# Reordering the front of a mixer kernel: modulation row in four column strips, per-k waits, position rows added by VectorE

## The chip, the cores and the metric

One core of a Trainium2 chip runs the program. Its engines are TensorE (PE), VectorE (DVE), ScalarE (ACT), GpSimd (POOL) and SyncE (SP, which here only issues DMAs). Each takes its instructions in the order in which they are written; they are tied to each other by semaphores. The metric is the device time of one execution in microseconds (us); lower is better.

## The reference

```python
x = x + pos_embed_2d(n)[None]                       # first 512 columns by row, last 512 by column
sh_x, sc_x, gt_x = modulation(c, w_mod, b_mod)      # silu(c) @ w_mod + b_mod, in three parts of 1024
sh_c, sc_c, gt_c = modulation(c_ctx, w_mod, b_mod)
hx = rmsnorm(x, g_pre) * (1 + sc_x) + sh_x          # x is 2048 x 1024
hc = rmsnorm(ctx, g_pre) * (1 + sc_c) + sh_c        # ctx is 256 x 1024
ux = hx @ w_in                                      # 2304 columns: 18 tiles of 128
vc_lru = hc @ w_in[:, :512]                         # 4 tiles of 128
# then three branches (RG-LRU in both directions, pooling, conformer conv), gates, an output
# product with w_out, and x + gt_x * rmsnorm(o, g_post)
```

All is float32. A product is made of three matmuls in the one-pass format of TensorE: each operand is split into a rounded high half and a low half (what the rounding left), and high x high, high x low and low x high are summed.

## The kernel before

The program has a front, a middle (the remaining tiles of the input projection, with the scans, the convolution and their loads between them) and a tail (the output product). The change touches the front alone: about the first 142 us.

**What the front does.** The 2304 positions come in five groups: group 0 is the context (2 row tiles of 128 x 1024), groups 1 to 4 are the four chunks of x (4 row tiles each). A group goes through these steps:

- SP loads its rows (`load_rows`), and for groups 1 to 4 the position rows of the chunk (`load_pos`, 1 MB into the one buffer `posr`).
- POOL adds the position rows to the left half of each tile (`add_rows`, L615); DVE adds the position columns, which are the same for each tile (`add_cols`, L1159), to the right half.
- ACT squares both halves and sums them (`squares`, L896); DVE adds the sums, ACT takes a root (`root`), DVE inverts it and scales the rows (`normalise`, L1164 to L1169).
- PE transposes the rows, 128 x 128 at a time (`transposes`, L1501), into four PSUM banks, one for each of the eight slices k of 128 columns in turn.
- For each k, ACT scales and shifts the slice by the modulation into one of four slots of `fbuf` (`modulate`, L913), POOL rounds it to the high half (`hi_group`, L602), DVE makes the low half (`lo_group`, L1177). The slot is free for k + 4 once both are done.
- PE multiplies it by a tile of `w_in` (a unit, `project`, 24 matmuls over the eight k). Group 0 has four units U0 to U3 with 256 columns; groups 1 to 4 have two each (unit 0 and 1 for group 1, to unit 6 and 7 for group 4), with 512 columns. A tile of `w_in` has its halves made by ACT (`w_hi`) and DVE (`w_lo`). ACT empties the bank of a unit into one of two slots of `ustage` (`evac`), and SP stores the slot to memory (`store_u`). The third evacuation and all later ones wait until the slot's last store has landed (`s_us`).

**The modulation.** `w_mod` comes in eight blocks `wm` of 1 MB. For each block PE runs eight matmuls with two columns of silu(c) and silu(c_ctx) held and 256 columns streamed (L1481), into two partitions of a PSUM bank. DVE copies these rows out (`mod_rows`), PE turns them into columns (L1489), and DVE makes scale and shift (`scales`). Group 0's `modulate` waits for them.

**What sets the order.** The order on each engine is written out by hand, and nothing moves at run time: what stands behind an instruction that waits, waits too. On PE, half of the transposes of the next group stand ahead of each unit, and a unit waits for all eight low halves of its group at its first matmul. On SP the loads stand in one row, and the stores of U0 to U3 come behind the last of them.

Of the kernel before, what the change touches and what calls it, by code (L numbers as in the profile page):

```python
# [4 lines left out]
P = 128  # L5
# [25 lines left out]
for _name, _w in (("c", 16), ("b_mod", 16), ("g_pre", 8), ("lru_ba", 8), ("lru_bx", 8), ("lam", 8),  # L31
                  ("conv_w", 16), ("conv_b", 4), ("pool_scale", 2), ("conf_dw_b", N_CONV),
                  ("ln_g", 2), ("ln_b", 2), ("pool_edge", 32)):
    PAR[_name] = _n
    _n += _w
# [68 lines left out]
def mixer_kernel(nc, x, ctx, par, w_mod, b_gate, g_post, w_in, gate_w, pool_w, conv_dw, conf_pw, w_out,  # L104
# [6 lines left out]
    with es:  # L111
# [47 lines left out]
        posr = a2.take("posr", [P, TPC, CH])  # L159
# [3 lines left out]
        mrow = a2.take("mrow", [2, 2 * D])  # L163
# [105 lines left out]
        s_wm = [sem(f"wmod_in{m}") for m in range(8)]  # L269
        s_mrow, s_modT = sem("mod_rows"), sem("mod_turned")  # L270
        s_cs, s_mod, s_sc, s_kl = sem("silu_c"), sem("mod_psum"), sem("scales_ready"), sem("lru_consts")
        s_xin = [sem(f"x_in{g}") for g in range(NCH + 1)]
        s_pr, s_pad, s_pcd = sem("posrow_in"), sem("posrow_added"), sem("poscol_added")
# [4 lines left out]
        s_wr, s_whi, s_wlo = [sem(f"w_raw_in{b}") for b in range(2)], sem("w_hi"), sem("w_lo")  # L278
# [137 lines left out]
        def _(sp):  # L416
# [7 lines left out]
            def load_pos(g):  # L424
                if g >= 2:
                    sp.wait_ge(s_pad, TPC * (g - 1))
                sp.dma_start(posr[:], pos_row[g - 1]).then_inc(s_pr, 16)

            def load_w(w):
                if w >= 2:  # L430
# [3 lines left out]
                sp.dma_start(w_raw(w), w_in[W_JOBS[w][0]]).then_inc(s_wr[w % 2], 16)  # L434
# [11 lines left out]
            for m in range(8):  # L446
# [17 lines left out]
            load_pos(3)  # L464
# [55 lines left out]
            for U in range(N_CU):  # L520
                store_u(U)
            for n in range(GATES_AFTER[-1] + 1):
                if n == 0:
                    load_pos(4)
# [72 lines left out]
        def _(pool):  # L597
# [12 lines left out]
            def add_rows(gi):  # L610
                pool.wait_ge(s_xin[gi], 16 * TPC)
                pool.wait_ge(s_pr, 16 * gi)
                for i in range(TPC):
                    r = rows(gi, i, 0, KD // 2)
                    g.tensor_tensor(out=r, in0=r, in1=slices(posr[:, i, :]), op=ALU.add).then_inc(s_pad, 1)  # L615

# [8 lines left out]

            first, second = range(0, KD // 2), range(KD // 2, KD)
            add_rows(1)
            hi_group(0)
            hi_group(1, first)
            add_rows(2)  # L630
            hi_group(1, second)
            add_rows(3)
            for gi in range(2, NCH + 1):
                hi_group(gi, first)
                if gi + 2 <= NCH:
                    add_rows(gi + 2)
                hi_group(gi, second)
# [227 lines left out]
        def _(act):  # L865
# [7 lines left out]
            def w_hi(w):  # L873
                act.wait_ge(s_wr[w % 2], 16 * (w // 2 + 1))
# [6 lines left out]
            def squares(gi):  # L881
                for i in range(GROUPS[gi][1]):
                    T = tiles_before(gi) + i
                    if gi == 0:
                        if i == 0:
                            act.wait_ge(s_xin[0], 16 * (CTX // P))
                    else:
                        act.wait_ge(s_pad, TPC * (gi - 1) + i + 1)
                        act.wait_ge(s_pcd, TPC * (gi - 1) + i + 1)
                    if T:  # L890
                        act.wait_ge(s_sq, T)
                        act.wait_ge(s_sqh, T)
                    if i == 0 and gi:
                        act.wait_ge(s_ssum, gi)
                    for h, done in ((0, s_sqh), (1, s_sq)):
                        a.activation(slices(junk[h][:]), rows(gi, i, 4 * h, 4 * h + 4), ACT.Square,  # L896
                                     accum_out=sq2[:, 2 * i + h:2 * i + h + 1]).then_inc(done, 1)
# [83 lines left out]
            squares(0)  # L981
            root(0)
            w_hi(1)
            squares(1)
            root(1)
            act.wait_ge(s_sc, 1)
            modulate(0)
            w_hi(2)
            modulate(1, first)
            evac(0)  # L990
            modulate(1, second)
            w_hi(3)
            squares(2)
            evac(1)
            root(2)
            evac(2)
            evac(3)
            for gi in range(1, NCH + 1):
                if gi < NCH:
                    modulate(gi + 1, first)  # L1000
                if gi + 2 <= NCH:
                    squares(gi + 2)
                    root(gi + 2)
                evac(N_CU + 2 * gi - 2)
                if gi < NCH:
                    modulate(gi + 1, second)
                if gi == NCH:
                    w_hi(4)
                evac(N_CU + 2 * gi - 1)

# [104 lines left out]
        def _(dve):  # L1115
# [11 lines left out]

            v.memset(epsc, EPS).then_inc(s_kl, 1)
# [25 lines left out]
            def add_cols(gi):  # L1154
                dve.wait_ge(s_xin[gi], 16 * TPC)
                dve.wait_ge(s_posc, 16)
                for i in range(TPC):
                    r = rows(gi, i, KD // 2, KD)
                    v.tensor_tensor(out=r, in0=r, in1=slices(posc[:]), op=ALU.add).then_inc(s_pcd, 1)  # L1159

# [582 lines left out]
```

## Time and profile before

| | us |
|---|---|
| median of 3 runs | 842.26 (840.31 to 844.33) |
| the profiled execution's own time | 844.24 |
| span of its trace, first to last instruction | 842.1 |
| mean granted TensorE clock over the span | 0.958 |

Busy: PE 91%, DVE 63%, ACT 53%, POOL 41% of the span. In the page's 40 slices of 21 us, PE is busy for 6, 5, 9, 6 and 8 tenths of the first five and for 9 tenths (90% or more) of nearly all of the middle.

How to read it: times in the rows are us from the span's start. A row of a timeline gives start, length, engine, line and operation, what it writes and reads, how many instructions it merges, and in brackets how long the engine stood idle before it and what ended that. A matmul's recorded length is longer than the distance to the next, since they overlap. Rows of waits and chains name the engine or the DMA that came last.

### The profile page before, as it was taken

To read this page: it belongs to the slowest core of one execution; us is meant where nothing else is said; L and a number is where in the kernel's file an instruction comes from. 1 tells how busy PE (TensorE), PEld (TensorE's weight loads), DVE (VectorE), ACT (ScalarE), POOL (GpSimd) and SP (SyncE) were. 2 spreads that over 40 slices of the span, in tenths; PEclk is the share of its full clock that TensorE was granted. 3 is DMA by queue.
4 is the path that set the end of the run, shared out by engine and by line. 5 is a ranking of instruction groups with operands and counts; after the bars stand their busy time and mean duration, and the time that the engine had idled before them with its cause. 6 is when DMAs were issued, how large, how long until landed. Compare 5 with 4: busy or idle time off the path is not lost.

```text
span 842.1 us, 9900 instructions
## 1 busy us (share of the span) xinstructions
PE 766.2 (91%) x3468; PEld 615.2 (73%) x3468; DVE 529.4 (63%) x749; ACT 448.1 (53%) x743; POOL 343.2 (41%) x373
## 2 busy tenths in 40 slices
PE   6596899899899896999987999799989999999997
PEld 2275687788678785888766887477767788888885
DVE  4389854638966789489958284755543556575622
ACT  4265751698856972887846675145423323444311
POOL 0258644365543653454543355333210125452521
PEclk9897899999999998999989999899999999999999
DMA  9995013334444354333543223435328676968532
GB/s 366 359 302 161 26 39 117 71 92 128 150 110 121 88 161 128 123 109 114 164 133 113 60 88 127 127 113 155 108 76 291 217 235 219 295 227 277 178 126 85
DMA packets 89217, 130.09 MB, mean 154 GB/s; under 512 B 22768, under 2 KB 54128, under 8 KB 87632
## 3 DMA queue, kind: packets, MB, share of 16 engines
q1 hardware_dynamic: 84800, 115.44, 42.5%
q0 software_dynamic: 4368, 14.03, 6.3%
q8 instruction: 27, 0.44, 0.2%
q14 instruction: 22, 0.18, 0.1%
HBM read 91.17 MB, written 38.27 MB: 154 GB/s over the span
## 4 chain that ended last, share of the span: by engine, by line
PE 60%; DVE 16%; ACT 6%; issue 5%; DMA 5%; POOL 4%; SPq 3%; DVEq 0%; ACTq 0%; POOLq 0%
PE bank L1473 19%; PE bank L1474 19%; PE bank L1475 19%; SPq L422 2%; DVE xc L1126 2%; DVE gacc L1126 2%; DVE xg L1159 1%; DVE Qb L1272 1%; DVE xg L1169 1%; DMA scratch_u<-ustage 1%; DVE Ib L1262 1%; DVE xTl L1177 1%; POOL spl L687 1%; DMA posc<-in_pos_col 1%; PE bank L1501 1%
## 5 line engine op out<-in xcount | busy, mean ns | idle before, releaser
L1473 PE MATMUL bank<-xTh,wh 128*128 128x512 f32 (+1 forms) x592 | 234.8, 397 | 7.9 <-DVE wl L1152 4.2
L1475 PE MATMUL bank<-xTh,wl 128*128 128x512 f32 (+1 forms) x592 | 232.0, 392 | 0.0
L1474 PE MATMUL bank<-xTl,wh 128*128 128x512 f32 x576 | 227.9, 396 | 0.0
L1473 PEld LDWEIGHTS bank<-xTh,wh 128*128 128x128 f32 x592 | 113.6, 192 | 32.1 <-DVE wl L1152 4.8
L1475 PEld LDWEIGHTS bank<-xTh,wl 128*128 128x128 f32 x592 | 113.2, 191 | 23.8
L1474 PEld LDWEIGHTS bank<-xTl,wh 128*128 128x128 f32 x576 | 110.7, 192 | 23.4 <-issue 0.5
L1473 PE MATMUL bank<-xTh 128*128 128x512 f32 (+1 forms) x272 | 105.4, 387 | 8.9 <-DVE ewl L1152 6.9
L1474 PE MATMUL bank<-xTl,xTh 128*128 128x512 f32 x256 | 99.6, 389 | 0.0
L1475 PE MATMUL bank<-xTh,xTl 128*128 128x512 f32 x256 | 99.6, 389 | 0.0
L929 ACT ACTIVATE ustage<-bank 128x512 f32<-128x512 f32 x56 | 33.1, 594 | 112.9 <-PE bank L1475 96.4
L602 POOL TENSOR_SCALAR sph<-xc 128x512 fp32r<-128x512 f32 (+1 forms) x36 | 26.6, 753 | 119.6 <-PE bank L1475 89.0
L1473 PEld LDWEIGHTS bank<-xTh 128*128 128x128 f32 x272 | 52.1, 192 | 19.4 <-DVE ewl L1152 7.1
L602 POOL TENSOR_SCALAR xTh<-yb 128x512 fp32r<-128x512 f32 x32 | 19.9, 621 | 105.9 <-DVE yb L1408 105.9
L1126 DVE SCALAR_TENSOR_TENSOR xc<-vbuf,prm,xc 128x512 f32<-128x512 f32 (+1 forms) x60 | 54.8, 913 | 2.1
L1475 PEld LDWEIGHTS bank<-xTh,xTl 128*128 128x128 f32 x256 | 48.0, 188 | 10.1
L1474 PEld LDWEIGHTS bank<-xTl,xTh 128*128 128x128 f32 x256 | 48.0, 188 | 9.9
L1108 ACT ACTIVATE sqj<-bank 128x512 f32<-128x512 f32 x32 | 18.8, 593 | 60.2 <-PE bank L1475 60.2
L697 POOL TENSOR_TENSOR Ib<-Ib,xc 128x512 f32<-128x512 f32 (+1 forms) x40 | 47.5, 1211 | 0.2
L687 POOL TENSOR_TENSOR spl<-xc,sph 128x512 fp32r<-128x512 f32 (+1 forms) x36 | 46.5, 1309 | 0.3
L602 POOL TENSOR_SCALAR xTh<-fbuf 128x512 fp32r<-128x512 f32 (+1 forms) x40 | 33.5, 858 | 32.3 <-ACT fbuf L913 32.1
L706 POOL TENSOR_TENSOR yrow<-yrow,Qb 128x512 f32<-128x512 f32 x16 | 28.8, 1803 | 40.5 <-DVE sml L1279 21.7
L1481 PE MATMUL bank<-wm,sml 128*2 128x256 f32 x128 | 31.1, 407 | 15.2 <-DMA wm<-in_w_mod 15.2
(188 smaller groups left out, 1476.4 us busy)
## 6 DMA issues: line engine op xcount, KB each, us to landing
scratch_u<-ustage SPq DMA_DIRECT2D x72, 256.0 KB, 3.2
wraw<-in_w_in SPq DMA_DIRECT2D x18, 512.0 KB, 4.4
wm<-in_w_mod SPq DMA_DIRECT2D x8, 1024.0 KB, 11.6
xg<-in_x SPq DMA_DIRECT2D x16, 512.0 KB, 8.9
yb<-scratch_y SPq DMA_DIRECT2D x32, 256.0 KB, 3.9
gb<-scratch_u SPq DMA_DIRECT2D x32, 256.0 KB, 5.1
xres<-in_x SPq DMA_DIRECT2D x16, 512.0 KB, 4.8
out<-tout SPq DMA_DIRECT2D x15, 512.0 KB, 3.0
```

The costliest lines, as they stand in the source:

```text
L422: sp.dma_start(rows(g, i, 0, KD), src[i * P:(i + 1) * P, :].rearrange("p (k j) -> p k j", j=P)).then_inc(s_xin[g], 16)
L602: return g.tensor_scalar(dst, src, 1.0, 1.0, ALU.mult, ALU.mult)
L687: g.tensor_tensor(out=spl[:, d, 0:n], in0=xc_piece(c), in1=sph[:, d, 0:n].bitcast(f32), op=ALU.subtract).then_inc(s_sl, 1)
L697: g.tensor_tensor(out=I, in0=I, in1=xc_piece(c), op=ALU.mult).then_inc(s_ix, 1)
L706: g.tensor_tensor(out=yc, in0=yc, in1=Qb[:, d, :], op=ALU.add).then_inc(s_ya, 1)
L929: ins = a.activation(ustage[:, U % U_SLOTS, :], pu[U][:], ACT.Copy)
L1108: a.activation(sqj[:, h * CH:(h + 1) * CH], ob[m % 4][h][:], ACT.Square, accum_out=ss2[:, h:h + 1]).then_inc(s_osq, 1)
L1126: return v.scalar_tensor_tensor(out=out, in0=in0, scalar=sc, in1=in1, op0=op0, op1=op1)
L1473: mm(out, wh_, xh_, start=first, stop=False)
L1474: mm(out, wh_, xl_, start=False, stop=False)
L1475: return mm(out, wl_, xh_, start=False, stop=last)
L1481: ins = mm(bank[4 + m // 2][0:2, (m % 2) * 256:(m % 2) * 256 + 256], cs[:, 2 * k:2 * k + 2], wm[:, m, k, :], start=(k == 0), stop=(k == KD ...
```

## The change

- **Modulation row.** silu(c) is padded with zeros to 32 columns (`csw`), and slice k of a block goes to partitions 32 (k mod 4) and up of the bank: four column strips, each summed over two k. DVE copies all 128 partitions, and the turn is a matmul with a small constant `sel` that adds the strips up. The turn of block pair m - 1 stands behind the products of pair m.
- **Loads.** All of `w_mod` comes ahead of x. The fourth tile of `w_in` no longer waits for anything, `posr` has two buffers, and the position rows of group 3 come ahead of the rows of group 4.
- **Adds.** DVE adds the position rows too; POOL only rounds.
- **Squares by halves.** ACT squares the right halves of a group's tiles first, as DVE adds the columns, and the left halves later.
- **PE order.** The transposes of a group stand together, behind both units of the group before. U0 and units 0, 2, 4 and 6 wait for the low half of each k just ahead of its matmuls.
- **ACT and DVE order** follow, as below.

ACT around the modulation of group 1 (`fbuf` is written by `modulate`, `ustage` by `evac`; `u_stored0` is the landing of the store of U0). Before:

```order
L902 ACTIVATE sml<-sml 128x4 [waits square_sums]
L913 ACTIVATE fbuf<-bank,sml 128x256 [waits transposed,scales_ready]
L913 ACTIVATE fbuf<-bank,sml 128x256 [waits transposed] x3
L913 ACTIVATE fbuf<-bank,sml 128x256 [waits hT_lo,hT_hi,transposed] x4
L879 ACTIVATE xTh<-ewraw 128x8x128 [waits mod_psum,w_raw_in0]
L913 ACTIVATE fbuf<-bank,sml 128x512 [waits hT_lo,hT_hi,transposed] x4
L922 ACTIVATE ustage<-bank 128x256 [waits unit_done]
L913 ACTIVATE fbuf<-bank,sml 128x512 [waits hT_lo,hT_hi,transposed] x4
```

The same place now:

```order
L875 ACTIVATE bank,sml<-xg 128x512 [waits squares,square_sums,poscol_added] x4
L901 ACTIVATE ustage<-bank 128x256 [waits unit_done]
L862 ACTIVATE xTh<-ewraw 128x8x128 [waits mod_psum,w_raw_in3]
L875 ACTIVATE bank,sml<-xg 128x512 [waits squares_half,square_sums,posrow_added] x4
L901 ACTIVATE ustage<-bank 128x256 [waits unit_done]
L881 ACTIVATE sml<-sml 128x4 [waits square_sums]
L901 ACTIVATE ustage<-bank 128x256 [waits u_stored0,unit_done]
L892 ACTIVATE fbuf<-bank,sml 128x512 [waits hT_lo,hT_hi,transposed] x4
L901 ACTIVATE ustage<-bank 128x256 [waits u_stored1,unit_done]
L892 ACTIVATE fbuf<-bank,sml 128x512 [waits hT_lo,hT_hi,transposed] x4
```

The third and fourth evacuation, which wait for stores, moved from behind the modulation of group 1 to ahead of its two halves.

SP from the rows of group 3 on. Before:

```order
L422 DMA xg<-in_x 128x8x128 x4
L434 DMA ewraw<-in_w_in 128x1024 [waits w_lo]
L422 DMA xg<-in_x 128x8x128 x4
L427 DMA posr<-in_pos_row 128x2048 [waits posrow_added]
L478 DMA scratch_uc<-ustage 128x256 [waits unit_evacuated] x4
L427 DMA posr<-in_pos_row 128x2048 [waits posrow_added]
L478 DMA scratch_u<-ustage 128x512 [waits unit_evacuated] x6
```

The same place now:

```order
L424 DMA xg<-in_x 128x8x128 x4
L429 DMA posr_66<-in_pos_row 128x2048 [waits posrow_added]
L424 DMA xg<-in_x 128x8x128 x4
L479 DMA scratch_uc<-ustage 128x256 [waits unit_evacuated] x4
L429 DMA posr_65<-in_pos_row 128x2048 [waits posrow_added]
L479 DMA scratch_u<-ustage 128x512 [waits unit_evacuated] x6
```

One position load more stands ahead of the last four row loads; the stores are behind them as before.

DVE from the low halves of group 1 to the scaling of group 2. Before:

```order
L1177 TENSOR_TENSOR xTl<-fbuf,xTh 128x512 [waits hT_hi] x4
L1159 TENSOR_TENSOR xg<-xg,posc 128x4x128 [waits poscol_in,x_in2]
L1159 TENSOR_TENSOR xg<-xg,posc 128x4x128 x3
L1177 TENSOR_TENSOR xTl<-fbuf,xTh 128x512 [waits hT_hi] x4
L1152 TENSOR_TENSOR ewl<-ewraw,xTh 128x1024 [waits w_hi]
L1164 TENSOR_TENSOR sml<-sml 128x4 [waits squares]
```

The same place now:

```order
L1170 TENSOR_TENSOR xTl<-fbuf,xTh 128x512 [waits hT_hi] x4
L1145 TENSOR_TENSOR xg<-xg,posc 128x4x128 [waits poscol_in,x_in2]
L1145 TENSOR_TENSOR xg<-xg,posc 128x4x128 x3
L1170 TENSOR_TENSOR xTl<-fbuf,xTh 128x512 [waits hT_hi] x4
L1151 TENSOR_TENSOR xg<-xg,posr_65 128x4x128 [waits posrow_in0]
L1151 TENSOR_TENSOR xg<-xg,posr_65 128x4x128 x3
L1145 TENSOR_TENSOR xg<-xg,posc 128x4x128 [waits poscol_in,x_in3]
L1145 TENSOR_TENSOR xg<-xg,posc 128x4x128 x3
L1157 TENSOR_TENSOR sml<-sml 128x4 [waits squares_half,squares]
```

Eight adds now stand between the low halves of a group and the scaling of the next; before, the columns of group 3 stood behind that scaling and the rows were POOL's.

The diff, without declarations and what the rows above show:

```diff
@@ SP
+                if g >= 3:
+                    sp.wait_ge(s_pad, TPC * (g - 2))
+                sp.dma_start(posr[g % 2][:], pos_row[g - 1]).then_inc(s_pr[g % 2], 16)
...
-                if m == 3:
+                if m == 5:
                     load_w(1)
-                if m == 5:
-                    load_rows(1)
-                    load_pos(1)
-                    sp.dma_start(posc[:], pos_col).then_inc(s_posc, 16)
             load_w(2)
+            sp.dma_start(posc[:], pos_col).then_inc(s_posc, 16)
+            load_rows(1)
+            load_pos(1)
+            load_w(3)
             load_rows(2)
             load_pos(2)
             load_rows(3)
-            load_w(3)
+            load_pos(3)
             load_rows(4)
-            load_pos(3)
@@ ACT
             for gi in range(1, NCH + 1):
+                evac(N_CU + 2 * gi - 2)
+                if gi + 2 <= NCH:
+                    squares(gi + 2, 1, range(TPC))
                 if gi < NCH:
-                    modulate(gi + 1, first)
...
+                    modulate(gi + 1)
+                else:
                     w_hi(4)
                 evac(N_CU + 2 * gi - 1)
+                if gi + 2 <= NCH:
+                    squares(gi + 2, 0, range(TPC))
+                    root(gi + 2)
@@ DVE
+            v.tensor_copy(csw[:, :, 0:2], cs.rearrange("p (k s) -> p k s", s=2)).then_inc(s_csw, 1)
...
             w_lo(0)
             normalise(0)
             w_lo(1)
+            mod_rows(range(4))
+            scales()
+            w_lo(2)
+            lo_group(0, first)
+            add_cols(1, range(0, 2))
+            lo_group(0, second)
+            add_cols(1, range(2, 4))
+            add_rows(1)
+            w_lo(3)
+            normalise(1)
...
             for gi in range(2, NCH + 1):
                 lo_group(gi, first)
                 if gi < NCH:
-                    normalise(gi + 1)
+                    add_rows(gi + 1)
+                lo_group(gi, second)
                 if gi + 2 <= NCH:
                     add_cols(gi + 2)
-                lo_group(gi, second)
+                if gi < NCH:
+                    normalise(gi + 1)
@@ PE
+                    strip = slice(32 * (k % 4), 32 * (k % 4) + 32)
+                    ins = mm(bank[4 + m // 2][strip, (m % 2) * 256:(m % 2) * 256 + 256], csw[:, k, :], wm[:, m, k, :],
+                             start=(k < 4), stop=(k >= 4))
...
+            for m in range(4):
+                mod_product(2 * m)
+                mod_product(2 * m + 1)
+                if m:
+                    mod_turn(m - 1)
+            mod_turn(3)
...
+                    if low_from is not None:
+                        pe.wait_ge(s_hl, low_from + k + 1)
...
             transposes(0)
-            transposes(1, first)
...
+            transposes(1)
             for gi in range(1, NCH + 1):
+                unit(2 * gi - 2)
+                unit(2 * gi - 1)
                 if gi < NCH:
-                    transposes(gi + 1, first)
-                unit(2 * gi - 2)
-                if gi < NCH:
-                    transposes(gi + 1, second)
-                unit(2 * gi - 1)
+                    transposes(gi + 1)
```

## Rows read from the trace of the kernel before

**Rows 1.** The page: the chain that ended last, share by engine.
```profile
PE 60%; DVE 16%; ACT 6%; issue 5%; DMA 5%; POOL 4%; SPq 3%; DVEq 0%; ACTq 0%; POOLq 0%
```

**Rows 2.** Timeline of PE in the front: start us, us, instruction, idle before.
```profile
6.52 22.72 PE L1481 MATMUL bank<-wm,sml 128*2 128x256 f32 x96 [6.52 <-DMA wm<-in_w_mod]
...
37.88 8.43 PE L1481 MATMUL bank<-wm,sml 128*2 128x256 f32 x32 [8.65 <-DMA wm<-in_w_mod]
...
79.45 1.97 PE L1501 MATMUL bank<-ident,xg 128*128 128x128 f32 x16 [1.50 <-DVE xg L1169]
...
99.93 0.76 PE L1473 MATMUL bank<-xTh,wh 128*128 128x512 f32 x1 [3.71 <-issue]
...
141.73 0.50 PE L1473 MATMUL bank<-xTh,wh 128*128 128x512 f32 x1 [0.97 <-DVE wl L1152]
```

**Rows 3.** Windows: us, busy by engine (x), PEclk, DMA share, GB/s.
```profile
14.00:17.80 3.80, 3.80 (x18) 1.36 (x17) 0.83 (x3) 3.00 (x7) 0.00 (x0) 1.00 1.00 417
...
49.60:55.00 5.40, 4.78 (x24) 3.78 (x24) 4.03 (x9) 5.25 (x10) 4.13 (x8) 0.68 1.10 288
...
65.60:72.40 6.80, 0.00 (x0) 0.00 (x0) 6.80 (x8) 3.68 (x13) 5.60 (x6) 0.68 0.67 206
72.40:77.90 5.50, 5.44 (x24) 5.19 (x24) 5.10 (x6) 0.57 (x2) 5.50 (x4) 0.50 0.07 24
...
95.00:110.00 15.00, 11.29 (x53) 9.37 (x52) 11.57 (x18) 10.14 (x24) 4.12 (x5) 0.77 0.07 25
```

**Rows 4.** Timeline of SP's queue: second tile of w_in; from group 4's rows on.
```profile
4.98 0.49 SPq L434 DMA_DIRECT2D wraw<-in_w_in  x1
...
55.05 7.01 SPq L422 DMA_DIRECT2D xg<-in_x  x4
66.09 0.33 SPq L427 DMA_DIRECT2D posr<-in_pos_row  x1
66.47 12.25 SPq L478 DMA_DIRECT2D scratch_uc<-ustage  x4
```

**Rows 5.** DMAs by window of issue: count, KB, us to landing; last, all stores of U0-U3.
```profile
wraw<-in_w_in SPq DMA_DIRECT2D x1, 512.0 KB, 14.0
...
xg<-in_x SPq DMA_DIRECT2D x1, 512.0 KB, 7.4
...
scratch_uc<-ustage SPq DMA_DIRECT2D x1, 128.0 KB, 5.1
...
DMA to landing us min/median/max: 1.7/2.3/5.1
```

**Rows 6.** Timeline of ACT in the front: modulations and evacuations.
```profile
49.59 4.17 ACT L913 ACTIVATE fbuf<-bank,sml 128x256 f32<-128x256 f32 x8 [6.00 <-DVE sml L1194]
...
54.60 2.78 ACT L913 ACTIVATE fbuf<-bank,sml 128x512 f32<-128x512 f32 x4
58.22 0.39 ACT L922 ACTIVATE ustage<-bank 128x256 f32<-128x256 f32 x1 [0.84 <-PE bank L1475]
...
108.78 2.79 ACT L913 ACTIVATE fbuf<-bank,sml 128x512 f32<-128x512 f32 x4
...
135.35 0.60 ACT L929 ACTIVATE ustage<-bank 128x512 f32<-128x512 f32 x1 [4.84 <-PE bank L1475]
```

**Rows 7.** Timeline of DVE in the front: adds, low halves, one scaling.
```profile
61.42 6.21 DVE L1159 TENSOR_TENSOR xg<-xg,posc 128x512 f32<-128x512 f32 x4
...
79.31 2.90 DVE L1159 TENSOR_TENSOR xg<-xg,posc 128x512 f32<-128x512 f32 x4
...
96.94 6.54 DVE L1177 TENSOR_TENSOR xTl<-fbuf,xTh 128x512 fp32r<-128x512 f32 x8
106.49 0.17 DVE L1164 TENSOR_TENSOR sml<-sml 128x4 f32<-128x4 f32 x1 [3.01 <-ACT bank L896]
...
107.24 2.74 DVE L1169 TENSOR_SCALAR xg<-xg,sml 128x1024 f32<-128x1024 f32 x4
110.50 3.72 DVE L1177 TENSOR_TENSOR xTl<-fbuf,xTh 128x512 fp32r<-128x512 f32 x4 [0.51 <-POOL xTh L602]
```

More of the change, by code:

```diff
@@ L158, in mixer_kernel @@
         ewl = a2.take("ewl", [P, 2, KD, P], f32r)
-        posr = a2.take("posr", [P, TPC, CH])
+        posr = [a2.take(f"posr{b}", [P, TPC, CH]) for b in range(2)]
         posc = a2.take("posc", [P, CH])
@@ L162, in mixer_kernel @@
         ident = a2.take("ident", [P, P])
-        mrow = a2.take("mrow", [2, 2 * D])
+        mrow = a2.take("mrow", [P, 2 * D])
+        csw = a2.take("csw", [P, KD, 32])
         a3 = Area(r0, end)
@@ L272, in mixer_kernel @@
         s_xin = [sem(f"x_in{g}") for g in range(NCH + 1)]
-        s_pr, s_pad, s_pcd = sem("posrow_in"), sem("posrow_added"), sem("poscol_added")
+        s_pr, s_pad, s_pcd = [sem(f"posrow_in{b}") for b in range(2)], sem("posrow_added"), sem("poscol_added")
         s_sqh, s_ssum, s_el = sem("squares_half"), sem("square_sums"), sem("exp_lam")
@@ L608, in _ @@
                             pattern=[[-1, P]], channel_multiplier=1).then_inc(s_id, 1)
[L610 to L615, printed above, removed]
             def hi_group(gi, ks=range(KD)):
@@ L624, in hi_group @@
                     round_hi(xTh[:, k, a:b], fbuf[:, idx % 4, 0:b - a]).then_inc(s_hh, 1)
[L626 to L637, printed above, removed]
+            for gi in range(NCH + 1):
+                hi_group(gi)
             pool.wait_ge(s_hl, 8 * (NCH + 1))
@@ L879, in w_hi, with squares @@
                 a.activation(W_JOBS[w][1][0], w_raw(w), ACT.Copy).then_inc(s_whi, 1)
-            def squares(gi):
-                for i in range(GROUPS[gi][1]):
+            def squares(gi, h, tiles):
+                for i in tiles:
                     T = tiles_before(gi) + i
+                    done = s_sq if h else s_sqh
                     if gi == 0:
-                        if i == 0:
-                            act.wait_ge(s_xin[0], 16 * (CTX // P))
-                    else:
-                        act.wait_ge(s_pad, TPC * (gi - 1) + i + 1)
-                        act.wait_ge(s_pcd, TPC * (gi - 1) + i + 1)
+                        act.wait_ge(s_xin[0], 16 * (CTX // P))
+                    else:
+                        act.wait_ge(s_pcd if h else s_pad, TPC * (gi - 1) + i + 1)
+                        act.wait_ge(s_ssum, gi)
                     if T:
[L891 to L897, printed above, removed]
+                        act.wait_ge(done, T)
+                    a.activation(slices(junk[h][:]), rows(gi, i, 4 * h, 4 * h + 4), ACT.Square,
+                                 accum_out=sq2[:, 2 * i + h:2 * i + h + 1]).then_inc(done, 1)
             def root(gi):
@@ L1152, in w_lo, with add_cols, add_rows @@
                 v.tensor_tensor(out=l, in0=w_raw(w), in1=h.bitcast(f32), op=ALU.subtract).then_inc(s_wlo, 1)
-            def add_cols(gi):
+            def add_cols(gi, tiles=range(TPC)):
                 dve.wait_ge(s_xin[gi], 16 * TPC)
                 dve.wait_ge(s_posc, 16)
-                for i in range(TPC):
+                for i in tiles:
                     r = rows(gi, i, KD // 2, KD)
                     v.tensor_tensor(out=r, in0=r, in1=slices(posc[:]), op=ALU.add).then_inc(s_pcd, 1)
+            def add_rows(gi):
+                dve.wait_ge(s_pr[gi % 2], 16 * ((gi + 1) // 2))
+                for i in range(TPC):
+                    r = rows(gi, i, 0, KD // 2)
+                    v.tensor_tensor(out=r, in0=r, in1=slices(posr[gi % 2][:, i, :]), op=ALU.add).then_inc(s_pad, 1)
             def normalise(gi):
@@ L1543, in gates @@
                 ins.then_inc(s_pg, 1)
-            first, second = range(0, KD // 2), range(KD // 2, KD)
             transposes(0)
-            transposes(1, first)
             pe.wait_ge(s_sc, 1)
-            pe.wait_ge(s_hl, 8)
             for U in range(N_CU):
```

94 lines of the change are left out of this document (41 added, 53 removed).

## The prediction, made before the changed kernel ran

> **What bounds the kernel now.** I read the chain first: PE carries 60% of it, DVE 16%, DMA 5% [rows 1]. Then the timeline of PE, for where PE itself stands idle. In the middle it hardly does, so a shift of the front's end should pass through one for one. In the front it waits for `w_mod` until 6.5 and again for 8.65 us, then from 65.6 to 72.4 and from 96.2 to 99.9, and unit 8, the first of the middle, starts at 141.73 [rows 2, 3]. The windows add the clock: behind each such gap PE has half its clock (1.2 GHz of 2.4), as from 72.4 to 77.9 [rows 3]. Third the queue of SP and the landings, fourth ACT and DVE.
>
> The reader is to see three things there. SP issues the rows of group 4 until 62.06 because the queue is full, and only then comes to the stores [rows 4]. The first store of the context units needed 5.1 us to land, the quickest 1.7 [rows 5]: it was issued 0.4 us behind 1 MB of position rows [rows 4]. So a store waits for what was issued before it. And before the change this hurt nobody, as the modulation of group 1 (54.60) was not behind an evacuation that needs it [rows 6].
>
> **The change: where everything is held.** On ACT the evacuation of U2 now stands ahead of the modulation of group 1, and it waits until the store of U0 has landed. That store is issued behind all row loads, of which it needs none. Queued behind the evacuation on ACT are the modulation of groups 1 to 4 and the squares of groups 2 to 4. POOL's roundings wait for the modulation, DVE for the roundings, with the adds and scalings of the later groups behind them, and PE for the low halves, with all projections behind.
>
> When does it land? The last tile of group 4 was issued at about 60.3 (a fourth of 7.01 before 62.06 [rows 4]) and landed 7.4 later, at 67.7 [rows 5]. The bytes up to there are the same, plus the 1 MB of position rows of group 3 that is now ahead: 1.05 MB at 417 GB/s [rows 3] is 2.5 us. So the rows land at 70.2, SP is free for the store at 64.6, and the store lands behind the rows, at about 71.0. From below: if it could overtake, 64.6 + 1.7 = 66.3. From above: the extra MB at 288 GB/s (3.6) and 1.7 for the store, 73.0. I take 71.0, since the 5.1 us of the first store is the nearest row.
>
> The Trainium skill (DMA: Bandwidth & Descriptors, Queues, rings and completion order) says that each DMA engine takes the descriptors of its ring in order, though completion is not in order for an issuing engine as a whole. By that rule the store could be ahead of the last rows on single DMA engines, but not land as a whole much before them: the lower end of 66.3 would fall away, and with it the first rival below. The 5.1 us agree [rows 5].
>
> **What this hides.** The modulation row before: 96 matmul records for six blocks in 22.72 us, 3.79 a block [rows 2]. In four strips a block can cost between a fourth of it, 0.95, and all of it. The first turn on PE waits for a copy on DVE that stands behind the low half of the second tile of `w_in`. This tile landed at 4.98 + 14.0 = 19.0 [rows 4, 5], now behind 2 MB more, at 24.0; with two halves (128x1024, twice a 0.7 pass each) and the copy, PE goes on at about 27.5. At full price the last four blocks end at 42.7, with 2 us for the clock at 44.7; from the last product to the first modulation it took 49.59 - 46.31 = 3.3 [rows 2, 6], so 48. Group 0 and the adds of group 1 need 5.4 (eight modulations in 4.17 and the last halves), 8 adds at 0.72 and a scaling of 3.5: group 1 is scaled at 63 at the latest. At the low price the last block ends at 27.5 + 3.8 = 31.3 and group 1 would be scaled at 49.3; its rows and positions, 3.1 MB behind `w_mod`, hold it up to some 54 (an estimate: they land at about 41, 10 us after the last block, and then come adds, squares and scaling). Both are before 71.0. So neither the strips nor the per-k waits of U0 have a term in the sum: 0 at either price, as the store covers them. The per-tile adds and the squares by halves before 71 are covered too.
>
> **From 71.0 on,** with durations where POOL adds nothing beside them: four adds 2.9 (beside POOL's adds 6.2, the upper end; POOL now only rounds); four low halves behind finished roundings 3.3 (half of 6.54); a scaling from the sum of squares on, 106.49 to 109.98, 3.5; from a first modulation (108.78) to the fourth low half (110.50 + 3.72) 5.4 [rows 6, 7]; four transposes 0.7 with the step to ACT (1.97 for 16 [rows 2], an estimate); three matmuls of the last k 0.7; a unit 5.4 (from 135.35 to 0.97 before 141.73 [rows 2, 6]).
>
> - Group 1: evacuation 0.4 [rows 6], modulation from 71.4. Low halves to 76.8, columns of group 2 to 79.7, low halves to 83.0. PE ends unit 0 at 83.7 and unit 1 at 89.1. But DVE adds the rows of group 2 (85.9) and the columns of group 3 (88.8) and scales group 2 (92.3). PE waits 3.2 us.
> - Group 2, from 92.3: 0.7 + 5.4 + rows of group 3 2.9 + 3.3, then DVE 2.9 + 3.5: 111.0. PE: 0.7 + 5.4 + 2.9 + 3.3 + 0.7 + 5.4 = 18.4: 110.7. DVE is late by 0.3.
> - Group 3: PE 18.4, to 129.4; the scaling of group 4 is done at 126.8.
> - Group 4, no adds: 0.7 + 5.4 + four more at 0.93 (3.72 / 4) + 0.7: unit 6 ends at 139.9.
> - Unit 8 starts 6.4 later (before: 141.73 - 135.35): 146.3, against 141.73. That is +4.6.
>
> The steady price is plain in this: before, PE did the next transposes ahead of each unit, and now in groups 2 to 4 the first matmul waits for transpose, modulation, rounding and low half, and in groups 2 and 3 also for four adds. Nothing covers this, since PE has no other work in the front.
>
> **The clock.** Behind the idle 3.71 us before 99.93 the window 95 to 110 has a mean of 0.77 [rows 2, 3]: 15 x 0.23 / 0.5 = 6.9 us at half clock, of which some 5.3 in unit 2, which cost 2.6. Group 1 starts cold too, but DVE's 3.2 us cover it. In each of groups 2, 3 and 4 PE now does transposes, pauses, starts k by k and in two of them pauses again. The nearest row is the window 49.60 to 55.00, where PE does transposes and short pauses and the clock has a mean of 0.68 [rows 3]. Each group can lose 0 to 2.6, so 0 to 7.8 in all, and I take 4, the middle.
>
> **Sum.** 842.1 + 4.6 + 4.0 = 850.7 of span. The execution's own time is 2.14 above its span, so 852.8 against 844.24: +8.6. The median of the runs is 842.26, so 850.9 predicted. A measurement of this kernel can tell about 0.5%, 4.2 us, from no change.
>
> **The rivals.**
>
> 1. The hold is short or absent, and the change is faster. The mechanism: the store of U0 lands well ahead of the row loads, because the queue serves it between them. Then group 1's modulation starts as soon as it is scaled, at about 54 with cheap strips; everything behind moves up by 17 us: 834. It decides at a landing of 71.0 - 8.6 = 62.4: earlier than that, the change gains. Against it: SP's issue itself comes at 64.6 [rows 4], and 5.1 us to land [rows 5]. 10%.
> 2. The hold is there but the chain behind it is shorter: the store at 66.3 to 69, or no clock lost. 842.3 + 4.6 - 4.7 + 4 = 846 in the one case, 847 in the other, both together 842. For it: in groups 2 and 3 the roundings of the second half are done while DVE adds, so that DVE is never late for them, and PE is dense from there to the end of the next unit. 22%.
> 3. Each of groups 2 to 4 loses a clock period in full, and the delay of one is the idle time of the next: 842.3 + 4.6 + 7.8 = 854.7, up to 858 if adds take 1.0 instead of 0.72. For it: the windows at 0.68 and 0.77. Against it: of each group's 18.4 us PE is at work without a pause for the last 9 (low halves that are there already, 3.3, and a unit, 5.4). 18%.
> 4. The forecast, 847 to 854: 50%.
>
> Faster by over 0.5%: rival 1 and a sliver of 2, 0.12. Within 0.5%: most of rival 2, 0.20. Slower: the forecast and rival 3, 0.68. The range 840 to 858 leaves out rival 1 and the far ends; the forecast's own is 847 to 854.
>
> **What would show each step.** ACT: the evacuation of U2 (the third of 128x256) at about 71, its releaser the DMA of scratch_uc, and the first 128x512 modulation at 71 to 72. PE: an idle stretch that ends at about 74 with the first matmul of unit 0. The scaling of group 1 done before 63, that is 8 us or more ahead of its modulation. DVE: four adds in 2.9 us, and scalings of groups 2 and 3 at about 89 and 107. Unit 8 at 146 to 152. Half clock somewhere in each group. From unit 8 on, both traces the same distance apart to the end.
>
> Wrong would be: a third evacuation before 62; a first modulation of group 1 directly behind its scaling; or a distance between the traces that changes in the middle, which no row here announces.

## The result, and the profile after

The changed kernel takes 851.94 us (median of 4 runs, 850.40 to 853.38) against 842.40 of the kernel before: a ratio of 1.0107, with a 95% interval of 1.0088 to 1.0127. It is slower by 9.5 us; 850.9 was predicted. Its profiled execution (850.40, span 848.2) was the quickest of its runs, and that of before (844.24) lies at the upper end of its (840.31 to 844.33), so the two spans lie only 6.1 us apart. Of all executions below, one ran slow, the profiled one of own_slots (953.84 us at a mean granted clock of 0.752), so that the ratios leave it out and this kernel's trace is read from its second label, own_slots_2.

The page of the changed kernel, busy time by engine and the chain that ended last, share by engine:

```profile
PE 757.1 (89%) x3484; PEld 612.1 (72%) x3484; DVE 525.3 (62%) x767; ACT 450.5 (53%) x743; POOL 317.5 (37%) x357
...
PE 59%; DVE 14%; SPq 8%; ACT 5%; POOL 5%; DMA 4%; issue 4%; DVEq 0%; ACTq 0%; POOLq 0%
```

The share of SP's queue (SPq) has gone from 3% to 8% [rows 1]: the chain now runs through SP's issues, where the store of U0 stands behind the row loads. ACT shows the wait itself (start, length, instruction, idle before):

```profile
54.53 0.30 ACT L881 ACTIVATE sml<-sml 128x4 f32<-128x4 f32 x1
71.94 0.38 ACT L901 ACTIVATE ustage<-bank 128x256 f32<-128x256 f32 x1 [17.11 <-DMA scratch_uc<-ustage]
72.22 2.78 ACT L892 ACTIVATE fbuf<-bank,sml 128x512 f32<-128x512 f32 x4
```

ACT stands idle for 17.11 us until the store has landed, and the modulation of group 1 starts at 72.22, where it was 54.60 [rows 6]. SP's queue in the same kernel, from the rows of group 3 on:

```profile
46.52 10.61 SPq L424 DMA_DIRECT2D xg<-in_x  x4
57.17 1.44 SPq L429 DMA_DIRECT2D posr<-in_pos_row  x1
58.65 7.58 SPq L424 DMA_DIRECT2D xg<-in_x  x4
66.28 9.34 SPq L479 DMA_DIRECT2D scratch_uc<-ustage  x4
```

The store is issued at 66.28, directly behind the rows of group 4. Its landing, in the DMAs issued from 66 to 68 (count, KB, us to landing):

```profile
xg<-in_x SPq DMA_DIRECT2D x1, 512.0 KB, 7.0
scratch_uc<-ustage SPq DMA_DIRECT2D x1, 128.0 KB, 5.6
```

DVE, from the scaling of group 1 to that of group 2:

```profile
55.08 2.74 DVE L1162 TENSOR_SCALAR xg<-xg,sml 128x1024 f32<-128x1024 f32 x4
73.72 0.69 DVE L1170 TENSOR_TENSOR xTl<-fbuf,xTh 128x512 fp32r<-128x512 f32 x1 [15.90 <-POOL xTh L602]
74.92 3.12 DVE L1170 TENSOR_TENSOR xTl<-fbuf,xTh 128x512 fp32r<-128x512 f32 x3 [0.51 <-POOL xTh L602]
77.96 3.73 DVE L1145 TENSOR_TENSOR xg<-xg,posc 128x512 f32<-128x512 f32 x4
81.61 2.49 DVE L1170 TENSOR_TENSOR xTl<-fbuf,xTh 128x512 fp32r<-128x512 f32 x4
84.02 2.49 DVE L1151 TENSOR_TENSOR xg<-xg,posr 128x512 f32<-128x512 f32 x4
86.43 2.49 DVE L1145 TENSOR_TENSOR xg<-xg,posc 128x512 f32<-128x512 f32 x4
88.83 0.16 DVE L1157 TENSOR_TENSOR sml<-sml 128x4 f32<-128x4 f32 x1
```

Group 1 was scaled at 57.8 and lay there for 14 us. From 73.72 on DVE is the chain, with one pause of 0.51 us up to the sum at 88.83. PE, from the transposes that waited to the first unit of the middle:

```profile
73.04 3.67 PE L1507 MATMUL bank<-ident,xg 128*128 128x128 f32 x16 [13.20 <-ACT fbuf L892]
...
82.35 0.50 PE L1471 MATMUL bank<-xTh,wh 128*128 128x512 f32 x1 [1.84 <-DVE xTl L1170]
...
92.37 4.19 PE L1507 MATMUL bank<-ident,xg 128*128 128x128 f32 x32 [1.57 <-DVE xg L1162]
...
103.20 0.79 PE L1471 MATMUL bank<-xTh,wh 128*128 128x512 f32 x1 [3.29 <-DVE xTl L1170]
...
112.85 4.13 PE L1507 MATMUL bank<-ident,xg 128*128 128x128 f32 x32
...
123.62 0.80 PE L1471 MATMUL bank<-xTh,wh 128*128 128x512 f32 x1 [3.28 <-DVE xTl L1170]
...
133.31 4.13 PE L1507 MATMUL bank<-ident,xg 128*128 128x128 f32 x32
...
150.89 0.50 PE L1471 MATMUL bank<-xTh,wh 128*128 128x512 f32 x1 [0.92 <-DVE wl L1138]
```

Unit 8 starts at 150.89 against 141.73 [rows 2], 9.2 us later, close to the 9.5 us of the medians. The rest of the program is the same; in the profiled executions it took 697.3 us after the change and 700.4 before.

### The profile page after: what moved, and what is told of

It is laid out like the page before. It is cut to its first block, busy times and chain, and to the rows that moved or that the text cites. A ratio compares the mean times of both kernels' runs of the same rounds, so it can differ in the third digit from the quotient of the medians.

```text
span 848.2 us, 9931 instructions
## 1 busy us (share of the span) xinstructions
PE 757.1 (89%) x3484; PEld 612.1 (72%) x3484; DVE 525.3 (62%) x767; ACT 450.5 (53%) x743; POOL 317.5 (37%) x357
## 4 chain that ended last, share of the span: by engine, by line
PE 59%; DVE 14%; SPq 8%; ACT 5%; POOL 5%; DMA 4%; issue 4%; DVEq 0%; ACTq 0%; POOLq 0%
PE bank L1471 19%; PE bank L1472 19%; PE bank L1473 19%; SPq L424 6%; DVE xc L1108 3%; DVE xTl L1170 2%; DVE Qb L1270 2%; DVE xg L1151 1%; DVE Ib L1260 1%; DVE gacc L1108 1%; DMA vbuf<-scratch_u 1%; POOL spl L670 1%; POOL xTh L602 1%; SPq L429 1%; POOL yrow L689 1%
## 5 line engine op out<-in xcount | busy, mean ns | idle before, releaser
L1471 PE MATMUL bank<-xTh,wh 128*128 128x512 f32 (+1 forms) x592 | 237.2, 401 | 14.0 <-DVE xTl L1170 8.4
L602 POOL TENSOR_SCALAR sph<-xc 128x512 fp32r<-128x512 f32 (+1 forms) x36 | 25.7, 728 | 118.3 <-PE bank L1473 88.0
L1471 PEld LDWEIGHTS bank<-xTh 128*128 128x128 f32 x272 | 51.1, 188 | 11.8 <-issue 1.8
L1170 DVE TENSOR_TENSOR xTl<-fbuf,xTh 128x512 fp32r<-128x512 f32 x32 | 26.3, 874 | 31.1 <-POOL xTh L602 31.1
L1108 DVE SCALAR_TENSOR_TENSOR Qb<-Qb,bank 128x512 f32<-128x512 f32 (+1 forms) x40 | 24.3, 630 | 32.0 <-ACT bank L935 32.0
```

Source lines behind the costliest of these rows:

```text
L602: return g.tensor_scalar(dst, src, 1.0, 1.0, ALU.mult, ALU.mult)
L1108: return v.scalar_tensor_tensor(out=out, in0=in0, scalar=sc, in1=in1, op0=op0, op1=op1)
L1170: v.tensor_tensor(out=low_place(gi, k), in0=fbuf[:, idx % 4, 0:b - a], in1=xTh[:, k, a:b].bitcast(f32), op=ALU.subtract).then_inc(s_hl, 1)
L1471: mm(out, wh_, xh_, start=first, stop=False)
```

## The experiments

For each kernel the time is the median, and the ratio is to the kernel before, whose median in the three groups of runs was 842.24, 842.58 and 842.18. None leaves out any computation. From each trace I read three numbers: the first modulation of group 1 on ACT (`fbuf` 128x512), the start of unit 8 on PE (its first matmul, which waits for `wl`), and the span.

| kernel | modulation 1 | unit 8 | between | unit 8 to the end |
|---|---|---|---|---|
| before | 54.60 | 141.73 | 87.1 | 700.4 |
| after | 72.22 | 150.89 | 78.7 | 697.3 |
| own_slots_2 | 58.27 | 138.99 | 80.7 | 699.3 |
| early_stores | 63.16 | 142.39 | 79.2 | 699.0 |
| nostrips | 72.62 | 152.10 | 79.5 | 700.2 |
| own_nostrips | 66.35 | 146.72 | 80.4 | 701.2 |
| evac_late | 59.29 | 149.18 | 89.9 | 698.3 |
| own_pool_adds | 62.57 | 145.89 | 83.3 | 699.2 |
| interleaved | 56.70 | 137.21 | 80.5 | 698.3 |
| turn_early | 69.83 | 149.17 | 79.3 | 698.8 |
| own_turn_early | 54.49 | 134.65 | 80.2 | 700.8 |
| interleaved_early | 54.59 | 134.97 | 80.4 | 699.3 |

The last column is 699 with 2 us to either side, whatever the front does: what a front gives or takes reaches the end. The column before it is 79 to 81 where the loop over the groups is that of the change; evac_late has that loop too, but its wait lies behind the modulation and so inside this column.

**The hold, taken away by memory.** Each context unit is emptied into a slot of its own, so that no evacuation waits for a store.

```diff
+        cstage = a2.take("cstage", [P, N_CU, CTX])
...
-                if U >= U_SLOTS:
+                if U >= N_CU:
                     act.wait_ge(s_us[U % U_SLOTS], 16 * (U // U_SLOTS))
...
-                    ins = a.activation(ustage[:, U % U_SLOTS, 0:CTX], pu[U][:, 0:CTX], ACT.Copy)
+                    ins = a.activation(cstage[:, U, :], pu[U][:, 0:CTX], ACT.Copy)
```

> The changed kernel, but U0 to U3 are evacuated into four slots of their own, so the third and fourth evacuation wait for no store. Theory (the wait for the store of U0, from 54.8 to 71.9 us, holds the modulation of group 1): that modulation starts at 58 instead of 72.2, right behind its scaling, and everything behind moves up by 14 us, less what the rows of groups 3 and 4 (landed at 66 and 73) hold back: 838, ratio to before 0.995, to the changed kernel 0.984. Rival (the chain behind is the cause, and the wait was only covering a later one, for instance for the rows of groups 2 to 4): not under 848.

840.23 us, 0.9956 (0.9932 to 0.9979), against a forecast of 838 and a rival that wanted 848 or more. The same kernel under its second label:

> Own slots for U0 to U3 again, for a trace at an undisturbed clock, since the first one has 0.75 from end to end. Theory: first 128x512 modulation at 58 to 59 (72.2 in the changed kernel), unit 8 at 137 to 139 (150.9), 838 to 841 again.

839.86 us, 0.9967 (0.9950 to 0.9985). Its ACT:

```profile
54.43 0.36 ACT L902 ACTIVATE cstage<-bank 128x256 f32<-128x256 f32 x1
58.27 2.12 ACT L893 ACTIVATE fbuf<-bank,sml 128x512 f32<-128x512 f32 x3 [3.48 <-PE bank L1508]
```

The third evacuation waits for nothing, and the modulation only for the transposes. The hold is worth 851.94 - 839.86 = 12.1 us (11.8 by the ratios); without it the change is faster than before by 0.3 to 0.4%.

**The hold, shortened by order.** Two slots as in the change, but SP issues the stores of U0 and U1 behind the rows of group 3, ahead of the third position rows and group 4.

```diff
             load_rows(3)
+            store_u(0)
+            store_u(1)
             load_pos(3)
             load_rows(4)
```

> The changed kernel with its two slots, but SP issues the stores of U0 and U1 behind the rows of group 3, ahead of the position rows of group 3 and the rows of group 4. Theory (a store lands when what was issued before it has landed): issued at 57.3, with some 7 us queued ahead of it, it lands at 64.5 instead of 71.9, the modulation of group 1 starts at 65, all behind 7 us earlier: 844.5. Rival (a store pays its own time wherever it stands in the queue, and landed late because ScalarE or TensorE was): lands by 60, 840; or the rows of group 4, now later, come last: 851.

841.68 us, 0.9989 (0.9968 to 1.0010). Its ACT:

```profile
62.88 0.38 ACT L904 ACTIVATE ustage<-bank 128x256 f32<-128x256 f32 x1 [8.24 <-DMA scratch_uc<-ustage]
```

SP issued the store at 57.74 and it landed 5.1 us later, at 62.8. The forecast of 64.5 and 844.5 us gained too little, and the rival's landing by 60 did not come. The wait ends 9.1 us earlier than in the changed kernel, and unit 8 starts 8.5 us earlier; with slots of their own the modulation started 14.0 us earlier and unit 8 11.9. Two different edits of the same wait give back nearly what they take off it, so the hold is shown as the cause.

**The evacuations behind the modulation.** The evacuations of U2 and U3 stand behind `root(2)`.

```diff
             root(1)
-            evac(2)
             modulate(1, first)
-            evac(3)
             modulate(1, second)
...
             root(2)
+            evac(2)
+            evac(3)
```

> The changed kernel, but the evacuations of U2 and U3 stand behind the modulation of group 1 and the root of group 2 on ScalarE, as in the kernel before. The store of U0 lands at 72 as now. Theory: only unit 0 waits for it, for its bank; it starts at 72.5 with all eight low halves there and runs dense, unit 1 ends at 83.5, and group 2, whose adds and squares were done meanwhile, is transposed then instead of at 92.4: 9 us gained, 843. Rival (what matters is when the store lands, wherever the evacuation stands): 851.

851.11 us, 1.0090 (1.0060 to 1.0120): my theory (843) missed, and the rival's number came. The modulation starts at 59.29, but now something else waits. ACT, then PE, of this kernel:

```profile
76.10 0.30 ACT L881 ACTIVATE sml<-sml 128x4 f32<-128x4 f32 x1 [1.06 <-DVE sml L1157]
76.31 0.64 ACT L901 ACTIVATE ustage<-bank 128x256 f32<-128x256 f32 x2
```

```profile
76.77 0.76 PE L1471 MATMUL bank<-xTh,wh 128*128 128x512 f32 x1 [13.98 <-issue]
```

The root waits for DVE's sum of group 2, the evacuation stands behind the root, and unit 0 starts 0.5 us behind it, as it writes the bank that U2's evacuation frees. PE was held for 13.98 us. It was not the store that held it:

```profile
64.53 12.96 SPq L479 DMA_DIRECT2D scratch_uc<-ustage  x4
```

The store of U0 was issued at 64.53 and landed 5.4 us later, at 70.0, which is 6.3 us before the evacuation. So the rival had the number but not the reason. Moving the waiting instruction back past another that waits gained nothing.

**The strips.** All eight products of a block go to one strip of 32 partitions, and the turn reads only those.

```diff
-                    strip = slice(32 * (k % 4), 32 * (k % 4) + 32)
+                    strip = slice(0, 32)
...
-                             start=(k < 4), stop=(k >= 4))
+                             start=(k == 0), stop=(k == KD - 1))
```

> The changed kernel with one column strip of 32 for all eight slices in place of four strips. Theory: the products of a block cost 3.8 us again instead of 1.9, the last block ends about 8 us later, group 1 is scaled at 66 instead of 58, still ahead of the store at 71.9: no change, 852 within 2 us. Rival (the strips carry a part of the time in the changed kernel): 856 to 860.

855.00 us, 1.0144 (1.0106 to 1.0182): above the forecast of 852 within 2, and below the rival's 856. Unit 8 starts 1.2 us later than with strips, and the evacuation at 72.34 instead of 71.94, released by the same store. The time is 3 us above the change's, but the intervals overlap: 0 to 3 us, not told apart. Both edits together:

> Both edits at once: slots of their own and one strip. Theory: with the wait for the store gone, the modulation row is on the path, so the strips are worth what they could not show before: group 1 is scaled at 66, 8 us later than with four strips, 846. Rival (with the wait gone the rows of groups 1 and 2 are what comes last): the same as with four strips and own slots, 838.

847.88 us, 1.0063 (1.0040 to 1.0085), where 846 was forecast, and unit 8 at 146.72 against 138.99: without the hold the strips are worth 7.7 us. With it the store covers nearly all of them.

**The front ahead of the hold, made quicker.** PE waited 7.3 us for DVE's first copy of the modulation row, which stood behind the low half of the second `w_in` tile. The first two copies now come ahead of it. First with the hold in place:

```diff
             normalise(0)
+            mod_rows(range(2))
             w_lo(1)
-            mod_rows(range(4))
+            mod_rows(range(2, 4))
```

> The changed kernel with two slots as it is, and on DVE the first two copies of the modulation row ahead of the low half of the second w_in tile. If the wait for the store of U0 covers all that comes before it, this gives nothing: 851 to 853, with the third evacuation at about 72 as before and group 1 scaled by 52, 6 us earlier than 57.8. If the front's computation has a share in the price, 846 to 848.

851.28 us, 1.0120 (1.0096 to 1.0144): no gain. DVE of this kernel scales group 1 from 50.72 on, 4.4 us earlier than without the edit. ACT waits longer instead. First DVE, then ACT:

```profile
50.72 2.74 DVE L1162 TENSOR_SCALAR xg<-xg,sml 128x1024 f32<-128x1024 f32 x4
```

```profile
69.55 0.38 ACT L901 ACTIVATE ustage<-bank 128x256 f32<-128x256 f32 x1 [19.07 <-DMA scratch_uc<-ustage]
```

The landing is 2.4 us earlier here: SP came to the store at 63.95 instead of 66.28. I take that for scatter between executions and not for the edit, as with the same loads ahead SP came to it at 63.62 in own_slots_2 and at 64.53 in evac_late; why it scatters is not known. The same edit with own slots:

> Own slots for U0 to U3, and on DVE the first two copies of the modulation row now stand ahead of the low half of the second w_in tile. With the hold gone the front should again be bound by this chain: in the run with own slots alone PE waited 7.27 us for that copy until 26.6 and the last block of w_mod came late, group 0 was modulated at 40.6 and group 1 at 58.3. Theory: the wait goes to the landing of the fifth block; group 0 modulated at 34 to 36, but the rows and position rows of group 1 land at about 41, so group 1 is modulated at 52 to 54 and unit 8 starts 4 to 6 us earlier: 834 to 836. Rival: the landings or DVE's adds set the start of group 1 (DVE has no idle time from 40.5 to 52), gain under 2: 838 to 840.

836.92 us, 0.9937 (0.9920 to 0.9954). PE of this kernel:

```profile
20.47 1.05 PE L1489 MATMUL bank<-prm,mrow 128*128 128x2 f32 x8 [0.32 <-DVE mrow L1178]
...
27.53 1.93 PE L1482 MATMUL bank<-wm,csw 128*32 128x256 f32 x16 [1.92 <-DMA wm<-in_w_mod]
```

The wait for DVE is gone and the landing of `w_mod` is the next bound. The modulation starts 3.8 us earlier than with own slots alone, unit 8 4.3 earlier. The forecast was 834 to 836, so it is short by about 1. This kernel beats both, before by 0.6%.

**The adds back on POOL.** Own slots, the position rows added by POOL where it did before.

```diff
@@ POOL
+            hi_group(1, first)
+            add_rows(2)
+            hi_group(1, second)
+            add_rows(3)
@@ DVE
-            add_rows(1)
...
-                if gi < NCH:
-                    add_rows(gi + 1)
```

> Own slots, with the position rows added by GpSimd again (two buffers kept), in the order of the kernel before. Theory (GpSimd's adds take 1.7 us each and make VectorE's adds beside them twice as long, 6.2 instead of 2.9 for four): group 1 is scaled 2 to 3 us later and group 2 too, 842 to 844. Rival (VectorE is what comes last between the low halves of a group, so 3.7 us off it in groups 2 and 3 is a gain): 834 to 836.

846.07 us, 1.0052 (1.0035 to 1.0069), worse than the theory by 2 and against the rival. DVE of this kernel, while POOL adds:

```profile
69.02 6.13 DVE L1163 TENSOR_TENSOR xg<-xg,posc 128x512 f32<-128x512 f32 x4
75.07 4.82 DVE L1182 TENSOR_TENSOR xTl<-fbuf,xTh 128x512 fp32r<-128x512 f32 x4
79.82 5.77 DVE L1163 TENSOR_TENSOR xg<-xg,posc 128x512 f32<-128x512 f32 x4
```

With the adds on DVE (own_slots_2) the same three take 3.72, 2.48 and 2.48. They lose 8.0 us, while DVE is spared four adds (2.48) in this stretch. Moving the adds from POOL to DVE is a gain of 6.2 us (846.07 - 839.86), though it fills the busier engine.

**PE's order.** Own slots, half of the transposes of the next group between the units of groups 2 and 3 again, the adds one group ahead, and the scaling right behind the low halves. ACT's order changes too: it does all eight squares of the next group between the two halves of a modulation. The cut shows PE's part.

```diff
             for gi in range(2, NCH + 1):
                 unit(2 * gi - 2)
+                if gi < NCH:
+                    transposes(gi + 1, first)
                 unit(2 * gi - 1)
                 if gi < NCH:
-                    transposes(gi + 1)
+                    transposes(gi + 1, second)
```

> Own slots, and from group 2 on the order is made so that PE need not wait for a chain: the adds of a group are one group ahead on VectorE (ahead of the low halves, not between them), the scaling comes right behind the low halves, and half of the next transposes stand between the two units of a group. Theory (the steady price of the changed order is transpose, modulation, rounding and low half ahead of the first matmul of each group, and adds between): groups 3 and 4 take about 15 to 17 us each instead of 20.4: 831 to 834. Rival (VectorE, busy 12 to 15 us in each group, is the bound in any order): 838 to 841, as with own slots alone.

839.91 us, 0.9964 (0.9947 to 0.9981): the rival's number (the theory said 831 to 834), and 80.5 us in the loop, where own_slots_2 has 80.7. DVE, then ACT, of this kernel in group 2:

```profile
88.29 0.69 DVE L1172 TENSOR_TENSOR xTl<-fbuf,xTh 128x512 fp32r<-128x512 f32 x1 [3.20 <-POOL xTh L603]
89.49 2.71 DVE L1172 TENSOR_TENSOR xTl<-fbuf,xTh 128x512 fp32r<-128x512 f32 x3 [0.51 <-POOL xTh L603]
...
92.85 2.74 DVE L1164 TENSOR_SCALAR xg<-xg,sml 128x1024 f32<-128x1024 f32 x4
```

```profile
86.31 0.58 ACT L909 ACTIVATE ustage<-bank 128x512 f32<-128x512 f32 x1
86.79 2.78 ACT L893 ACTIVATE fbuf<-bank,sml 128x512 f32<-128x512 f32 x4
```

DVE stands idle 3.20 us, and the next scaling is late by as much. What it waits for is ACT: from 80.04 to 86.79 ACT does the squares of group 3 and an evacuation without a pause, and only then the second half of the modulation. So a wait moved from PE to DVE, and ACT's new order made it. The run shows that this order of three engines together gains nothing; what PE's order is worth alone it does not show. With the early turn added:

> Own slots, half of the transposes between the units of groups 3 and 4 and the adds one group ahead, and the first two copies of the modulation row ahead of the low half of the second w_in tile. Theory: the same gain as with own slots alone, 4 to 6 us on 839.9: 834 to 836. Rival: no gain over 839.9, as DVE's adds in the middle of the front are one group ahead and wait for their rows (group 3 lands at about 60, group 4 at about 70), so an earlier group 1 only waits longer there.

836.62 us, 0.9929 (0.9911 to 0.9947), the same as own_turn_early: the gain is again that of the start alone.

## Why the prediction was right

- **The hold: right, and shown; its time in part by luck.** Landing predicted at 71.0, measured 71.9. The reason given, 5.1 us from the issue at 64.6, makes 69.7; the 71.0 is 6.4 us behind that issue and 0.8 behind the rows, and no row gives either. Measured were an issue at 66.28, 1.7 later, and 5.6 us to land: two errors of opposite sign. The last row tile was issued at 64.53 and took 7.0 us, so it landed at 71.5 and the store 0.4 us behind it. The store did not overtake the rows here; in own_slots_2 the two landed within 0.2 us of each other, the store first.
- **What it hides: right in its conclusion.** Group 1 was scaled at 57.8, between 54 and 63; the per-block cost was 1.82 to 1.94 in this trace, between 0.95 and 3.79. PE went on at 26.7 (predicted 27.5). In one strip group 1 was scaled at 65.6 (own_nostrips) and 66.1 (nostrips), so "63 at the latest" was too early, though still before the landing. turn_early shows zero for 4.4 us, nostrips 0 to 3 for the whole of the strips: the "0 at either price" was a little too sure at the upper one.
- **DVE's chain: right in sum, its terms off in both directions.** To the fourth low half it took 5.8 us (5.4 predicted), four adds beside POOL's roundings 3.7 (2.9), four low halves behind finished roundings 2.49 (3.3), adds alone 2.49 (2.9). The sums of groups 2 and 3 came at 88.8 and 107.3, predicted 88.8 (from which the scaling starts) and 107.
- **The period of a group and the clock.** From transposes to transposes it took 20.5 us twice, predicted 18.4 and a share of 4 for the clock. The first part, up to the fifth k (92.37 to 103.20), was 10.8 instead of 0.7 + 5.4 + 2.9 = 9.0; 0.7 of it is the fifth low half, which the prediction has in its next term. The second was 9.65 instead of 9.4; at PE's full pace its 36 matmuls are 8.1 (5.4 for 24), so about 1.5 went to the clock. The windows of the changed kernel over the second part of groups 2 and 3 (us, busy by engine, PEclk, DMA share, GB/s) agree: 9.6 x 0.15 / 0.5 = 2.9 us at half clock, which cost half of that.

```profile
103.20:112.80 9.60, 9.60 (x36) 7.83 (x37) 7.16 (x13) 3.90 (x12) 0.00 (x0) 0.85 0.07 27
...
123.60:133.30 9.70, 9.68 (x36) 7.86 (x37) 4.77 (x9) 1.40 (x4) 0.00 (x0) 0.85 0.07 27
```

  In group 4 the granted clock was 1.00 throughout (133.30 to 145.00), so of the 0 to 2.6 us allowed for each of three groups two took 1.5 and one nothing. So the clock took 3 us rather than 4, the adds beside the roundings took 1.6, and the shorter low halves gave some back. Unit 8 was predicted at 146.3 + 4.0 = 150.3 and came at 150.89. Part of that agreement is two errors of opposite sign.
- **"The steady price is plain in this": as a cause of the loss this step failed.** I charged the 4.6 us to PE's new order. But from the modulation of group 1 to unit 8 the new loop takes 79 to 81 us and the old one 87.1, and the table's own_slots_2 is faster than before although its modulation starts 3.7 us later. The price is there between the groups, and is won back at the two ends. The first modulations of groups 2, 3 and 4 on ACT, before and then in the changed kernel:

```profile
80.14 2.79 ACT L913 ACTIVATE fbuf<-bank,sml 128x512 f32<-128x512 f32 x4 [1.77 <-PE bank L1501]
...
97.73 3.00 ACT L913 ACTIVATE fbuf<-bank,sml 128x512 f32<-128x512 f32 x4 [2.98 <-DVE xTl L1177]
...
115.99 2.78 ACT L913 ACTIVATE fbuf<-bank,sml 128x512 f32<-128x512 f32 x4
```

```profile
93.07 3.45 ACT L892 ACTIVATE fbuf<-bank,sml 128x512 f32<-128x512 f32 x5
...
113.50 3.45 ACT L892 ACTIVATE fbuf<-bank,sml 128x512 f32<-128x512 f32 x5 [2.12 <-PE bank L1507]
...
133.95 3.45 ACT L892 ACTIVATE fbuf<-bank,sml 128x512 f32<-128x512 f32 x5 [5.29 <-PE bank L1507]
```

  From group to group it took 17.6 and 18.3 us before, and takes 20.4 twice. From group 1 to group 2 it was 25.5 and is 20.9, and from group 4 to unit 8 it was 25.7 and is 16.9. The 25.5 also holds PE's wait until 72.4 [rows 3], so it is not a pure price of the old order. In interleaved the same four stretches were 20.7, 19.0, 19.0 and 21.9: again what the middle gained the ends lost. Shown is that the adds on DVE shorten the loop (83.3 to 80.7) and the start too (62.57 to 58.27); how much of the rest is PE's order is not.
- **Rival 1** did not occur, as the store landed behind the rows; but own slots test what it says follows without the hold, and its price was too high: 839.9, not 834. The modulation starts at 58.3 and not at 54. The low price let the last block end at 31.3, with 0.95 a block from 27.5 on and nothing for the turns between; in the changed kernel it ended at 37.5. In own_turn_early it ended at 32.0, and there the modulation does start at 54.5. Its other 2 us are in the loop.
- **The distance beyond unit 8** stayed within the 697 to 701 of all kernels; the 3 us between these two profiled executions lie in that scatter, as the medians show 9.5.

So the change as a whole is a hold of some 12 us on everything, against some 2.5 us that the rest of it gains.

## What to carry to other kernels

Before an instruction that waits for a slot is moved forward, ask which transfer frees the slot and where that transfer is *issued*: here a store behind a row of loads landed when the loads had (71.9 against 71.5). Such a wait hides every gain ahead of it (strips 0 to 3 us with it, 7.7 without), so take it away before judging the rest of an edit. Moving it back is no cure if it then stands behind another wait; a second buffer or an earlier issue is.

## What the runs showed of the hardware

- DVE's speed depends on what POOL does beside it. Four adds of 128x512 in float32 took 2.49 us with POOL idle, 3.72 while POOL rounded beside the first three, and 5.8 to 6.1 while POOL was mostly adding; four low halves took 2.48 with POOL idle and 4.82 beside POOL's roundings and adds. The Trainium skill (GPSIMD Engine Reference, Specifications) says that the two engines share their interfaces to SBUF and that DVE instructions with two inputs there contend with POOL; the traces agree and give the price.
- What a block of the modulation costs in four strips goes by the granted clock. The windows (us, busy by engine, PEclk, DMA share, GB/s) over one block each in own_turn_early:

```profile
21.46:22.53 1.07, 1.07 (x17) 0.41 (x16) 0.00 (x0) 0.00 (x0) 0.00 (x0) 1.00 0.94 383
...
27.53:29.46 1.93, 1.93 (x16) 0.59 (x16) 0.21 (x1) 0.00 (x0) 0.00 (x0) 0.50 0.98 395
```

  In interleaved, two blocks took 3.64 us at a clock of 0.50 and the next two 1.93 at 1.00. So a block takes 0.97 to 1.07 us at 2.4 GHz and 1.82 to 1.93 at 1.2. In one strip (nostrips) two blocks took 7.09 us at a clock of 1.00, 3.55 each: at the same clock the strips are worth a factor of 3.3 or more. In the changed kernel all eight blocks took 1.82 to 1.94, the pace of half clock. A window there reads 1.00 all the same, but its trace holds no reading of the clock before 37.85, and a window without a reading shows 1.00. PE stood idle between its first blocks there (1.75, 3.10 and 7.26 us, the last before a turn), and in nostrips it went on from the first block to the fourth with one gap of 0.17 us. So the strips gained about 1.9 times in that kernel and not 3.3.
